# The pooling's product behind the index keys' group in the second block's projections

**Profile.** The page is one execution under the profiler, slowest core; times in us unless marked ns, Lnnn a source line. Parts: engine busy times, 40 slices in busy tenths (PEclk is TensorE's granted clock), DMA queues, the critical chain, the costliest instruction groups (busy, mean ns, idle before and its releaser), DMA issues. The chain is left out here.

```text
span 3668.4 us, 68775 instructions
## 1 busy us (share of the span) xinstructions
PE 3529.0 (96%) x27852; PEld 2687.7 (73%) x27852; DVE 1909.2 (52%) x4818; ACT 1587.0 (43%) x3591; POOL 420.7 (11%) x689
## 2 busy tenths in 40 slices
PE   6999999987999999989999999999998999999998
PEld 5877788865666666658787788777886777777765
DVE  4233333337777777524588778666684333333321
ACT  2233333223444444311676666777762344444320
POOL 0000000005444444300000000000000000000000
PEclk9999999998999999999999999999999999999999
DMA  9111111123222222231111114121115211111121
GB/s 304 54 47 53 53 53 53 53 92 130 86 80 78 81 75 75 78 130 58 50 50 55 52 51 162 63 67 55 58 59 192 76 52 68 50 48 66 44 86 41
DMA packets 137538, 282.10 MB, mean 77 GB/s; under 512 B 26400, under 2 KB 85680, under 8 KB 130736
## 3 DMA queue, kind: packets, MB, share of 16 engines
q1 hardware_dynamic: 129776, 268.42, 20.6%
q0 software_dynamic: 2304, 8.39, 0.6%
q10 hardware_dynamic: 5184, 1.48, 0.2%
HBM read 181.78 MB, written 96.47 MB: 76 GB/s over the span
## 5 line engine op out<-in xcount | busy, mean ns | idle before, releaser
L281 PEld LDWEIGHTS p_bank<-p_hT,w_in 128*128 128x128 f32 x3328 | 377.9, 192 | 12.1 <-issue 9.9
L2517 ACT ACTIVATE at_pT<-at_bank 128x512 f32<-128x512 f32 (+3 forms) x320 | 154.5, 531 | 534.5 <-PE at_bank L2415 534.0
L281 PE MATMUL p_bank<-p_hT,w_in 128*128 128x128 f32 x3328 | 382.5, 276 | 2.1 <-ACT p_hT L374 2.1
L1926 PEld LDWEIGHTS p_bank<-p_hT,w_in_rest 128*128 128x128 f32 x3072 | 346.5, 192 | 14.9 <-issue 12.4
L1926 PE MATMUL p_bank<-p_hT,w_in_rest 128*128 128x128 f32 x3072 | 351.0, 276 | 2.2 <-DVE p_st L2198 2.2
L2047 ACT ACTIVATE p_r<-p_acc,p_mid 128x384 f32<-128x384 f32 (+13 forms) x224 | 292.8, 1307 | 59.0 <-DVE p_acc L2225 54.5
L287 PE MATMUL p_bank<-w_in,p_hT 128*128 128x512 f32 (+2 forms) x1024 | 312.3, 463 | 0.0
L287 PEld LDWEIGHTS p_bank<-w_in,p_hT 128*128 128x128 f32 x1024 | 172.1, 191 | 117.6 <-issue 107.6
L1066 PE MATMUL b_banks<-b_wout,b_yT 128*128 128x512 f32 x512 | 248.0, 610 | 3.7 <-DVE b_yT L1410 2.2
L1917 PE MATMUL p_bank<-arena,p_hT 128*128 128x512 f32 (+2 forms) x768 | 244.7, 471 | 1.3 <-ACT p_hT L2041 1.3
L2097 ACT ACTIVATE p_r<-p_bank,p_wi 128x512 f32<-128x512 f32 (+3 forms) x304 | 168.1, 635 | 176.2 <-PE p_bank L2020 161.4
(11 more groups left out here) (407 smaller groups left out, 5805.4 us busy)
## 6 DMA issues: line engine op xcount, KB each, us to landing
arena<-stage SPq DMA_DIRECT2D x16, 1856.0 KB, 7.7
stage<-p_st SPq DMA_DIRECT2D x15, 1856.0 KB, 5.9
at_rest<-stage SPq DMA_DIRECT2D x16, 1280.0 KB, 6.0
stage<-p_pr SPq DMA_DIRECT2D x128, 128.0 KB, 1.8
p_ada<-in_ada_w SPq DMA_DIRECT2D x4, 2048.0 KB, 15.6
p_xt<-in_x SPq DMA_DIRECT2D x16, 512.0 KB, 3.3
b_x<-in_x SPq DMA_DIRECT2D x16, 512.0 KB, 3.3
x<-b_x SPq DMA_DIRECT2D x16, 512.0 KB, 2.7
```

What stands on the lines that cost most here:

```text
L281: last = mm(out, w_in[:, k, place(c):place(c) + P], hT[:, k, 1:P + 1], start=(k == 0), stop=(k == KD - 1))
L1926: last = mm(bank[:, m * P:(m + 1) * P], weights(k, c + m * P, c + (m + 1) * P), hTs[:, n % 2, k, :], start=(k == 0), stop=(k == KD - 1))
```

**Starting point.**

- time, median of 3 runs: 3671.64 us (3668.99 to 3676.8)
- the profiled execution's own time: 3670.16 us
- its span in the trace: 3668.4 us
- TensorE (PE) busy: 3529.0 us, 96%
- VectorE (DVE) busy: 1909.2 us, 52%
- ScalarE (ACT) busy: 1587.0 us, 43%
- GpSimd (POOL) busy: 420.7 us, 11%
- granted TensorE clock: 0.99 of full speed
- the second projections' tiles: about 1584 to 2274 us
- PE busy from 1640 to 1855 us: 208.74 us of 215
- PE busy from 1855 to 2070 us: 211.31 us of 215
- PE busy from 2070 to 2274 us: 201.76 us of 204

**Task.**

```python
h = rms_norm(x, norm_g)
q, k, v, qi, ki, wi, z_a, u_b, z_b, gates = jnp.split(h @ w_in, SPLIT_POINTS, axis=-1)
q = apply_partial_rope(rms_norm(q, q_norm_g), cos_a, sin_a)      # 8 heads of 64
k = apply_partial_rope(rms_norm(k, k_norm_g), cos_a, sin_a)      # 2 heads of 64
qi = apply_partial_rope(qi, cos_i, sin_i) * IDX_DIM ** -0.5      # 8 index heads of 32
ki = apply_partial_rope(ki, cos_i, sin_i)                        # one index key of 32
# per query: index scores over all earlier chunks, the best 256 keys, attention over those
a = dsa_attention(q, k, v, qi, ki, wi, k_sel) * jax.nn.silu(z_a)
# trailing means over 2, 4, 8, 16 tokens minus the token, then a 128x128 map per group
b = multiscale_pool(u_b, pool_w, pool_scale) * jax.nn.silu(z_b)
```

**Change tried.** The ring's order, TensorE's program and VectorE's program are changed together. On TensorE the pooling's product of the tile before moves from behind kv to behind ki. In the ring it changes places with ki. VectorE takes the group of ki and does the first part of queries and keys ahead of taking the product.

```diff
         for n in range(TILES + 1):
-            for name, m in (("q", n), ("q_turn", n - 1), ("k_turn", n - 1), ("kv", n), ("mix", n - 1), ("ki", n),
+            for name, m in (("q", n), ("q_turn", n - 1), ("k_turn", n - 1), ("kv", n), ("ki", n), ("mix", n - 1),
                             ("x_turn0", n + 1), ("x_turn1", n + 1), ("za", n), ("u", n), ("zb", n)):
...
                         if n < TILES:
                             loaded("kv", n)
                             yield from tokens("kv", n, C2_K, 256)
+                    elif s == 2:
+                        if n < TILES:
+                            loaded("ki", n)
+                            yield from tokens("ki", n, C2_QI, 296)
                         if n > 0:
                             mix(n - 1)
-                    elif s == 2 and n < TILES:
-                        loaded("ki", n)
-                        yield from tokens("ki", n, C2_QI, 296)
                         if n + 1 < TILES:
                             turn_x(n + 1)
...
                     if kind == "D" and s == 2:
+                        if n < TILES:
+                            first_of_qk(n)
                         if n > 0:
                             take_mixed(n - 1)
-                        if n < TILES:
-                            first_of_qk(n)
```

**Effect.** The kernel now needs 0.68% more time.

The changed kernel took 3697.14 us (median of 4 runs, 3696.59 to 3699.37) against 3670.31 us of the kernel before (4 runs, 3666.47 to 3676.8). The ratio is 1.0068 with a 95% interval of 1.0054 to 1.0083: it is slower by 26.8 us.

The account below looks back on a forecast made before the run. TensorE was taken to bound the changed stage; about 16 us of waits for late index queries, less some 3 us of other waits, made 13 us lost, giving 3685 us (range 3674 to 3692), slower by 0.35%.

Parts of the forecast that it names:

- A wait of TensorE's queue adds to the time: Projections stage: TensorE hardly pauses there, so its queue's waits add time, while work moved on VectorE alone does not.
- the sum: Whole kernel: about 16 us lost to late index-query fetches, less some 3 us of other waits, giving 13 us slower.
- The product's wait for ScalarE's copy of the queries would move to the group rather than vanish: TensorE ahead of the pooling's product: most of 7.8 us in five tiles moves to the index keys' group, same bank.
- The fetch would move by about 7.0 us in tile 3: SyncE's index-query fetch: issued at 1733.6 instead of 1726.60, landing at 1735.6, leaving TensorE standing about 5.5 us.
- the 16 of the sum: TensorE's waits for late index queries in three successive tiles: about 16 us lost, including 5.5 us and 5.4 us.
- the 7.5 us put down for it: Tile 5's index-query fetch: moves by about 7.5 us from 1817.41, landing near 1827 against 1821.59, a 5.4 us wait.
- Later tiles would have room for the later fetch: Later tiles: the search lags further behind the projections, leaving room for the fetch; no loss counted there.
- Some 3 us would come off: TensorE's waits for ScalarE's query copy and for za's bank, no longer waiting for the product: some 3 us saved.

**Why the direction was right and the size was half.**

The main cause of the measured loss (26.8 us, 3670.31 to 3697.14) is the late fetch of the index queries in tiles 3, 4 and 5. SyncE fetches these queries back from a tile's store, that store waited for the pooling's product to be taken, and the product was taken later: counted from the start of its tile, the fetch came 7.28, 8.55 and 6.33 us later in the three tiles. TensorE stood 17.6 us waiting for the three fetches, and worked at a lower clock behind each, which cost 7.5 us more. About 2 us came back in these tiles, and later tiles lost 3.7 us. With the new order kept and only the store of the queries freed from the product (the end of the tiles otherwise as changed) the kernel took 3673.91 us against 3675.57 before; with the old order kept and only the store delayed it took 3700.77 us against 3672.23.

Point by point, as the prediction put it:

- "A wait of TensorE's queue adds to the time." Right, but it adds more than its length. This is what the sum lacked.
- The product's wait for ScalarE's copy of the queries would move to the group rather than vanish. Right: 7.8 us ahead of the product became 8.5 us ahead of the group, in five places each. The bank of the ring is the same.
- The fetch would move by about 7.0 us in tile 3, and the wait would be 5.5 us there and 5.4 us two tiles on, with the tile between alike. Right: the delay was 7.28 us, and the waits were 5.83, 5.80 and 5.98 us, 17.6 us against the 16 of the sum. In tile 5 there was luck in it: the fetch moved by 6.3 us and not by the 7.5 us put down for it, but TensorE also came to the index product 1.8 us earlier in the tile, as the work ahead of it went faster.
- Later tiles would have room for the later fetch. Right for the fetch: no further wait on it appears in the trace. But these tiles lost 3.7 us by other ways, which the sum put at nothing (below).
- Some 3 us would come off, from the waits for ScalarE's copy and from za's wait for its bank of the ring. This missed in its reason: the waits for the copy grew from 7.8 to 8.5 us, and za, whose bank was now freed by ki in place of the product, still waited 1.5 us where it had waited 2.2.
- The sum of 13 us. This is the step that failed, and the time of 3685 us (3674 to 3692) with it. The term that was left out is the clock: the sum priced a wait at its length alone. Behind the wait of tile 3 the granted clock was 0.50 in the index product, which took 1.66 us for 0.93, and 0.61 on average in the next 5.9 us, where 32 matmul records took 6.02 us for 3.84. In tiles 4 and 5 the index product ran at 0.50 too, and the records behind it at 0.85 and 0.62. The three add 2.9, 1.5 and 3.0 us. From the 13 us of the sum to the 26.4 us between the two traces it is 7.5 us for the clock, 1.6 us for longer waits, about 1 us that did not come off, and 3.7 us in later tiles, less 0.4 us outside the tiles that were compared.

The sign of it stood in the trace of the kernel before. There TensorE's wait ahead of the pooling's product in tile 4 was followed by a group of ki of 5.84 us, at a clock of 0.70, where the same group of tile 3, with no wait ahead, took 4.15 us:

```profile
1721.61 4.15 PE L1917 MATMUL p_bank<-arena,p_hT 128*128 128x296 f32 x16
...
1764.72 1.13 PE L1951 MATMUL p_bank<-p_w,early_pw 128*128 128x128 f32 x8 [3.35 <-ACT p_pr L2071]
1765.69 5.84 PE L1917 MATMUL p_bank<-arena,p_hT 128*128 128x296 f32 x16
```

In the three tiles this makes 17.6 us of waits and 7.5 us of slower records. About 2 us come back, most of it because the product and the group of tile 5, slow behind the wait for the copy in the kernel before, together took 5.3 us in place of 6.9. That this is near the 3 us that were to come off is luck. The measured growth of the three tiles is 23.1 us. Tiles 6 to 15 grew by 3.7 us more, with the queries stored first by 0.6 us. Two tiles make the difference. In tile 9 TensorE waited 1.68 us for ScalarE's copy, and 0.24 us with the queries stored first. In tile 13 it waited 1.86 us for ScalarE in both, but only in the changed kernel did slower records follow (eight of the group's took 3.62 us for 2.26, at a clock of 0.61), some 1.7 us. ScalarE also waited for the store, which the prediction did not name: 21.8 us in five tiles. Of these 15.7 us lie in tiles 1 and 2, whose length did not change, and 3.0 us in tile 8, ahead of tile 9's longer wait; that the one led to the other is not shown.

The clock's part was tested by filling the three waits: six products whose results were overwritten ran in place of standing still. In tile 3 the index product then took 0.93 us and the records of za 3.84 us, at a granted clock of 1.00, though the fetch was as late and the DMA engines as busy. The three tiles came out only 4.6 us shorter, since the next wait, for the copy of the queries, was then followed by slower records: the group took 7.14 and 5.94 us where the changed kernel had 5.79 and 4.25. So it is shown that in these three places the clock fell because TensorE stood still; that this part of the loss could be had back in full by filling the waits is not, and the time of that run, 3694.64 us, has an interval (1.0051 to 1.0075 of the kernel before) that overlaps that of the changed kernel.

The Trainium skill, TensorE: Matmul & The Clock Gate, section "HAM oscillation — how this bites in real kernels", says that a TensorE which waits long enough for data between batches starts the next batch at the low clock, each time anew. The trace agrees: three waits for a DMA of 5.8 to 6.0 us, and a slow index product behind each of them (1.66, 2.09 and 2.08 us for 0.93, 1.14 and 1.14).

**What to carry to other kernels.**

Before moving the taking of a result, follow everything that hangs on its semaphore, the transfers above all: here the store of four results waited for the one that was moved, and a fetch of quite another result hung on that store. If the room of that chain is shorter than the move (here 1.5 us in tile 3 against 7), either leave the result where it is or split the store, so that what is wanted first waits for nothing else. Here the split took the loss away and gained nothing beyond it (3673.91 us against 3675.57). And a wait on TensorE of some 6 us should be priced with the slower clock behind it, here 1.5 to 3.0 us each; a shorter one can carry such a price too.

**What the runs showed of the hardware that was not expected.**

The clock of TensorE fell from full to half behind waits of 5.8 to 6.0 us and was full again within the next 8 us of work. It also fell behind shorter waits: behind 3.04 us for ScalarE the group ran at 0.72 on average in the changed kernel. Equal waits do not cost the same: behind 2.67 us the group took 4.25 us in the changed kernel, and behind 2.66 us it took 5.94 us in the kernel with the filled waits. Behind 1.86 us in tile 13 eight of its records took 3.62 us in the changed kernel and 2.26 us in the kernel that stores the queries first. Why is open.
